# A hybrid attention and pooling layer on eight cores: each core owns token blocks c and c+8 instead of 256 neighbouring tokens

### What does this kernel compute?

```python
h = rmsnorm(x, norm_mix_pre); proj = h @ w_in          # u_pool 512, q 512, k 512, v 512
pool_out = multiscale_pool(u_pool, w_pool)             # trailing means minus the token, per-group linear

def stick_breaking_attention(q, k, v):                 # per block of 128 queries
    z = einsum('bhqd,bhkd->bhqk', qi, kf) * scale
    causal = key_pos[None, :] < q_pos[:, None]
    log_1m_beta = where(causal, log_sigmoid(-z), 0.0)
    stick = cumsum(log_1m_beta, axis=3, reverse=True) - log_1m_beta
    a = where(causal, exp(log_sigmoid(z) + stick), 0.0)
    return einsum('bhqk,bhkd->bhqd', a, vf)

merged = concat([rms_normalize(pool_out) * pool_scale, rms_normalize(attn_out) * attn_scale])
x = x + rmsnorm(merged @ w_out, norm_mix_post)
h = rmsnorm(x, norm_ffn_pre)
up = causal_depthwise_conv(h @ w_up, conv_w, conv_b)   # 3 taps
gate, val = up[..., :D_FF], up[..., D_FF:]
x = x + rmsnorm((silu(gate) * val) @ w_down, norm_ffn_post)
```

### Which lines change?

A core now owns block c and block c+8 of 128 tokens. In the core's frame block c+8 ends the 2048 tokens, and block c ends the first 1024. So in groups 0 to 3 only the nearer block meets the keys, and in groups 4 to 7 both do. With two separate blocks there are two halos; own tokens take 2 x 130 columns (258 before), and with the lead of the pooling 2 x 146 (274 before). The halo rows of both blocks share one unit for each group, now from group 0 on; their values are products with the weights standing still and 512 value columns moving, gathered in a tile of their own, and at the end they are transposed (item "H") and joined to the other outputs. In groups 0 to 3 the value products stream the high and low weights of one block as one operand of 2 x 128 columns, and VectorE adds the two halves. In these groups there are five steps in place of nine, so the pieces of the projections are larger, and keys come two pairs of heads to a step. The inverse norms of groups 1 to 7, which the keys are scaled by, were spread over the partitions with a product on TensorE ("R"); for them they are now stored to DRAM by the queue and loaded back with a broadcast. The columns of x of the far block are loaded and split in the first stage, for the queries.

```diff
...
+    home = (n_sub // 2, 0)
...
+    def near(g):
+        return range(blocks) if g >= home[0] else range(1, blocks)
     units = []
     for g in range(n_sub):
         for p in range(pairs):
-            for t in range(blocks):
-                units.append((g, p, t, (t + 1) * P if g == 0 else SUB))
-            if p == 0 and g > 0:
-                units.append((g, None, 0, SUB))
+            for t in near(g):
+                units.append((g, p, t, SUB))
+            if p == (0 if g > 0 else pairs - 1):
+                units.append((g, None, 0, SUB if g > 0 else P))
     n_units = len(units)
...
+    value_parts = [[(0, 2), (2, 4), (4, 6), (6, 8)]] * 2 + [[(0, 3), (3, 6), (6, 8)]] * 3
+    value_parts += [[(0, 2), (2, 4), (4, 6), (6, 7), (7, 8)]] * (n_sub - 6) + [[(0, 2), (2, 4), (4, 6), (6, 8)]]
     for s in range(1, n_sub):
-        work = [[("V", s, q)] for q in range(1 if s == 1 else 0, len(value_parts[s]))] + [[("K", s, p)] for p in range(pairs)]
-        if s >= 2:
-            work[-pairs].insert(0, ("R", s))
+        work = [[("V", s, q)] for q in range(1 if s == 1 else 0, len(value_parts[s]))]
         group = [u for u in range(n_units) if units[u][0] == s - 1]
+        if len(group) - len(work) < pairs:
+            work += [[("K", s, p), ("K", s, p + 1)] for p in range(0, pairs, 2)]
+        else:
+            work += [[("K", s, p)] for p in range(pairs)]
         if s == n_sub - 1:
             work.append([("U", 0)])
         assert len(work) == len(group)
         for j, u in enumerate(group):
             steps.append((s, j, work[j]))
...
+            if i // per == 1:
+                return rows[:, ctx // blocks - one:ctx // blocks].rearrange("(c p) t -> p c t", p=P)
...
+                def send_rstd(s):
+                    first = row_place(s)
+                    sp.wait_ge(recip_done, root_index[first] + 1)
+                    sp.dma_start(rstd_rows[s].rearrange("(b p) -> p b", p=P), stat[:, 2, first:first + blocks], allow_slow_non_contiguous=True).then_inc(rstd_out, 16)
+                def load_rstd(s):
+                    sp.wait_ge(rstd_out, 16 * s)
+                    if s >= 2:
+                        sp.wait_ge(kst_done, pairs * (s - 1))
+                    sp.dma_start(rstd_b[s % 2][:, :], rstd_rows[s].partition_broadcast(P)).then_inc(rstd_in, 16)
...
-                    dve.wait_ge(rstd_ready, s + 1)
+                    dve.wait_ge(*((rstd_in, 16 * s) if s else (rstd_ready, 1)))
...
-                        o = o_ps[v % 2][:, 0:heads * 2 * HALO].rearrange("p (h s j) -> p h s j", h=heads, s=2)
-                        dve.tensor_tensor(o_acc[:, :, 0:HALO], o_acc[:, :, 0:HALO], o[:, :, 0, :], ALU.add).then_inc(half_added, 1)
-                        dve.wait_ge(half_added, g + 1)
-                        dve.tensor_tensor(o_acc[:, :, 0:HALO], o_acc[:, :, 0:HALO], o[:, :, 1, :], ALU.add).then_inc(o_added, 1)
+                        o = o_ps[v % 2][0:2 * halo_rows, 0:d_attn]
+                        if g == 0:
+                            dve.tensor_copy(o_halo[:, :], o).then_inc(o_added, 1)
+                        else:
+                            dve.tensor_tensor(o_halo[:, :], o_halo[:, :], o, ALU.add).then_inc(o_added, 1)
                         return
-                    acc = o_acc[:, 2 * p:2 * p + 2, HALO:]
-                    o = o_ps[v % 2].rearrange("p (e q) -> p e q", e=2)
+                    if g >= home[0]:
+                        acc = o_acc[:, 2 * p:2 * p + 2, :]
+                        dve.wait_ge(cleared, 2)
+                        dve.tensor_tensor(acc, acc, o_ps[v % 2].rearrange("p (e q) -> p e q", e=2), ALU.add).then_inc(o_added, 1)
+                        return
+                    acc = o_acc[:, 2 * p:2 * p + 2, P:]
+                    o = o_ps[v % 2].rearrange("p (e s q) -> p e s q", e=2, s=2)
                     if g == 0:
-                        dve.tensor_copy(acc, o).then_inc(o_added, 1)
+                        dve.tensor_copy(acc, o[:, :, 0, :]).then_inc(part_added, 1)
                     else:
-                        dve.tensor_tensor(acc, acc, o, ALU.add).then_inc(o_added, 1)
+                        dve.tensor_tensor(acc, acc, o[:, :, 0, :], ALU.add).then_inc(part_added, 1)
+                    dve.wait_ge(part_added, pair_count[v] + 1)
+                    dve.tensor_tensor(acc, acc, o[:, :, 1, :], ALU.add).then_inc(o_added, 1)
...
+                def join_halo():
+                    dve.wait_ge(pj_ready, use_of[("H",)] + 1)
+                    sums = bank_at[use_of[("H",)]]
+                    for part in range(2):
+                        for e in range(2):
+                            first = part * halo_rows + HALO * e
+                            rows_in = sums[rows_of(e), first:first + n_q * (2 * halo_rows + 2 * HALO)].rearrange("q (p c) -> q p c", p=n_q)[:, :, 0:halo_rows]
+                            halo = rows_in.rearrange("q p (k j) -> q p k j", k=blocks)[:, :, ::-1, 0:HALO]
+                            to = a_f[rows_of(e), :, :].rearrange("q p (t c) -> q p t c", t=blocks)[:, :, :, 0:HALO]
+                            if part == 0:
+                                last = dve.tensor_copy(to, halo)
+                            else:
+                                last = dve.tensor_tensor(to, to, halo, ALU.add)
+                        last.then_inc(halo_joined, 1)
...
+                def query_tokens(part, k):
+                    near_at = (part * kc + k) * 2 * SUB + 2 * SUB - one
+                    far = far_at[part] + k * one
+                    first = x_all[:, near_at:near_at + one]
+                    return bass.AP(tensor=first.tensor, offset=first.offset, ap=[list(first.ap[0]), [far - near_at, blocks], [1, one]])
...
+                        at = slice(HALO + t * one, (t + 1) * one)
                         pe.matmul(z_ps[u % 2][:, first:first + w], q_hi[:, h, at], k_both[g % 2][:, h, 0:w], start=True, stop=False)
-                        if g == 0:
+                        if g == home[t]:
...
-                        for h in range(heads):
-                            for b in range(blocks):
-                                m = pe.matmul(o_ps[v % 2][:, h * 2 * HALO:(h + 1) * 2 * HALO], v_both[g % 2][:, b, h, :, :], haloT[:, b, h, :, :],
-                                              start=(b == 0), stop=(b == blocks - 1))
+                        nb = w // P
+                        for b in range(nb):
+                            for part in range(2):
+                                m = pe.matmul(o_ps[v % 2][0:2 * halo_rows, 0:d_attn], haloT[:, b, :, :], v_both[g % 2][:, b, :, part, :],
+                                              start=(b == 0 and part == 0), stop=(b == nb - 1 and part == 1))
                         m.then_inc(values_done, 1)
                         return
                     slot = wT[pair_count[v] % 2]
                     for e in range(2):
                         for b in range(blocks):
-                            first = b * P if g == 0 else 0
+                            to, values = o_ps[v % 2][:, e * SUB:(e + 1) * SUB], v_both[g % 2][:, b, 2 * p + e, :, :]
+                            if g < home[0]:
+                                m = pe.matmul(to, values, slot[:, e * blocks + b, :, P:], start=(b == 0), stop=(b == blocks - 1))
+                                continue
                             for part in range(2):
-                                m = pe.matmul(o_ps[v % 2][:, e * SUB + first:(e + 1) * SUB], v_both[g % 2][:, b, 2 * p + e, :, :],
-                                              slot[:, e * blocks + b, part, first:], start=(b == 0 and part == 0), stop=(b == blocks - 1 and part == 1))
+                                m = pe.matmul(to, values, slot[:, e * blocks + b, part, :],
+                                              start=(b == 0 and part == 0), stop=(b == blocks - 1 and part == 1))
...
+                def turn_halo():
+                    bank = start_use(use_of[("H",)])
+                    pe.wait_ge(o_added, halo_values[-1] + 1)
+                    for p in range(n_q):
+                        m = pe.transpose(bank[:, p * 2 * halo_rows:(p + 1) * 2 * halo_rows], o_halo[:, p * P:(p + 1) * P],
+                                         ident[0:2 * halo_rows, 0:2 * halo_rows])
...
-        rows = laid(padded[c * SUB:c * SUB + seq])
-        position = np.arange(c * SUB - HALO, (c + 1) * SUB)
+        rows = laid(padded[c * P:c * P + seq])
+        position = np.concatenate([np.arange(first - HALO, first + P) for first in (c * P, half + c * P)])
...
```

More of the change, by code:

```diff
@@ L38 @@
 POOL_LEAD = 16
+FILL = 576
 def as_f32(ap):
@@ L71, in build @@
     n_ff = a["w_up"].shape[0]
-    own = HALO + SUB
-    lead = POOL_LEAD + own
+    blocks = SUB // P
+    one = HALO + P
+    one_lead = POOL_LEAD + one
+    own, lead = blocks * one, blocks * one_lead
+    home = (n_sub // 2, 0)
     part_kc = d_pool // P
-    blocks = SUB // P
     scale = HEAD_DIM ** -0.5
```

(125 more changed lines are left out.)

274 lines of the change are left out of this document (147 added, 127 removed).

### Where does the old version spend its time?

How to read it: one execution, slowest core, us unless ns; L and a number is a source line. 1 busy time by engine, 2 the same in 40 slices (tenths; PEclk the granted TensorE clock), 3 DMA queues, 4 the chain that set the end, 5 groups by cost and what they waited for, 6 DMA issues and landing times.

```text
span 597.8 us, 10783 instructions; the slowest of 8 cores (593.8 to 597.8 us)
## 1 busy us (share of the span) xinstructions
PE 561.2 (94%) x3902; PEld 522.1 (87%) x3902; DVE 446.7 (75%) x732; ACT 369.0 (62%) x685; POOL 219.5 (37%) x331
## 2 busy tenths in 40 slices
PE   5999999999999999999988898779799999999996
PEld 4888898989989899898988787779799999988884
DVE  2588877678777787777888998988998777754444
ACT  4687678457684576844656667554857566643442
POOL 3005536344362543623327744530245343440000
PEclk9999899999999999999999889979899999999999
DMA  7962331013210122110153213818575555554511
GB/s 215 286 185 65 112 106 56 18 36 107 70 57 17 50 93 72 58 53 0 56 177 109 53 41 85 255 64 276 154 234 177 182 177 177 181 173 130 186 35 70
DMA packets 30323, 69.43 MB, mean 116 GB/s; under 512 B 2752, under 2 KB 13248, under 8 KB 30272
## 3 DMA queue, kind: packets, MB, share of 16 engines
q1 hardware_dynamic: 30272, 68.76, 37.2%
HBM read 67.70 MB, written 1.05 MB: 115 GB/s over the span
## 4 chain that ended last, share of the span: by engine, by line
PE 32%; DVE 9%; issue 3%; ACT 3%; DMA 2%; POOL 2%; SPq 0%; DVEq 0%; ACTq 0%; POOLq 0%
PE o_ps L1737 7%; PE wT_ps L1737 7%; PE pj_ps L1737 6%; PE pj_ps L1806 5%; PE z_ps L1806 5%; DMA up_f<-in_w_up 2%; DVE stick L1049 1%; DVE wo_lo L1113 1%; DVE xo_lo L960 1%; POOL run L1400 1%; DVE a_f L1119 1%; DVE x_own L1302 1%; POOL weight L1379 0%; DVE wT L1062 0%; ACT beta L707 0%
## 5 line engine op out<-in xcount | busy, mean ns | idle before, releaser
L1379 POOL TENSOR_TENSOR weight<-beta,stick 128x512 f32<-128x512 f32 (+2 forms) x71 | 74.3, 1046 | 163.0 <-issue 103.4
L1049 DVE TENSOR_TENSOR_SCAN stick<-z_ps,carry,beta 128x256 f32<-128x256 f32 (+1 forms) x128 | 86.7, 718 | 4.6 <-ACT z_ps L708 3.6
L1480 PE MATMUL pj_ps<-x_hi,wk_hi 128*128 128x256 f32 x224 | 65.8, 294 | 1.2 <-DVE v_both L991 1.2
L1481 PE MATMUL pj_ps<-x_lo,wk_hi 128*128 128x256 f32 x224 | 63.9, 285 | 0.0
L1482 PE MATMUL pj_ps<-x_hi,wk_lo 128*128 128x256 f32 x224 | 63.8, 285 | 0.0
L1464 POOL TENSOR_TENSOR f_f<-conv,conv 128x256 f32<-128x256 f32 x22 | 30.7, 1394 | 89.6 <-ACT conv L924 55.6
L722 ACT ACTIVATE wT<-wT_ps 128x512 fp32r<-128x512 f32 (+1 forms) x64 | 37.4, 585 | 32.7 <-PE wT_ps L1657 31.9
L1062 DVE TENSOR_TENSOR wT<-wT_ps,wT 128x512 fp32r<-128x512 f32 (+1 forms) x64 | 42.8, 669 | 13.0 <-ACT wT L722 12.0
L1362 POOL TENSOR_TENSOR x_lo<-x_f,x_hi 128x512 fp32r<-128x512 f32 (+2 forms) x30 | 36.0, 1200 | 38.4 <-ACT x_hi L644 38.4
L778 ACT ACTIVATE up_hi<-up_f 128x1024 fp32r<-128x1024 f32 x30 | 31.7, 1058 | 28.5 <-PE o_ps L1737 15.9
L1008 DVE TENSOR_TENSOR k_both<-kst,k_both 64x256 fp32r<-64x256 f32 x64 | 26.9, 420 | 27.5 <-ACT k_both L685 27.0
(11 more groups left out here) (321 smaller groups left out, 1753.6 us busy)
## 6 DMA issues: line engine op xcount, KB each, us to landing
up_f<-in_w_up SPq DMA_DIRECT2D x30, 512.0 KB, 4.7
xn<-in_x_rows SPq DMA_DIRECT2D x14, 512.0 KB, 3.5
up_f<-in_w_down SPq DMA_DIRECT2D x14, 512.0 KB, 4.5
x_f<-in_xT SPq DMA_DIRECT2D x24, 256.0 KB, 2.8
mix<-in_w_up SPq DMA_DIRECT2D x12, 512.0 KB, 4.2
wo_f<-in_w_out SPq DMA_DIRECT2D x16, 256.0 KB, 2.7
mix<-in_w_down SPq DMA_DIRECT2D x6, 512.0 KB, 4.5
w_st<-in_w_v SPq DMA_DIRECT2D x8, 256.0 KB, 7.3
```

What stands on the lines that cost most here:

```text
L1049: last = dve.tensor_tensor_scan(stick[u % 2][rows, e, SUB - w:SUB][:, ::-1], rest[:, ::-1], beta[u % 2][rows, e, 0:w], start, ALU.mult, AL ...
L1379: pool.tensor_tensor(unit_view(weight[u % 2], u, 0, w), unit_view(beta[u % 2], u, 0, w), unit_view(stick[u % 2], u, SUB - w + 1, w), ALU.m ...
L1480: pe.matmul(bank, w_hi, m_hi, start=first, stop=False)
L1481: pe.matmul(bank, w_hi, m_lo, start=False, stop=False)
```

### What were the times without the change?

| | us |
|---|---|
| median of 3 runs | 600.31 (599.94 to 604.71) |
| profiled execution, span | 597.8 |
| TensorE busy (PE) | 561.2 (94%) |
| VectorE busy (DVE) | 446.7 (75%) |
| ScalarE busy (ACT) | 369.0 (62%) |
| GpSimd busy (POOL) | 219.5 (37%) |

### What was predicted before the run?

TensorE was taken to bound the attention stage. Savings of 19 us (groups 1 to 3), 3 (group 0), 3.6 (halo) and about 2.5 (spreads), together 28, less costs of 2.5 and about 1.5, gave 576 us, range 568 to 588.

### Faster or slower?

Run time went up by 11.6%.

The changed kernel took 673.5 us (median of 6 runs, 667.9 to 684.1) against 600.1 us (median of 6). The ratio is 1.116, with a 95% interval of 1.110 to 1.122: 11.6% slower, where 576 us had been forecast. In three of these six runs one die was granted a lower clock than the other; the ratio, and every ratio and time compared further on, comes from runs without that, which for the change means about 670 us (667.9, 672.2 and 672.3).

What follows compares the result with a forecast made beforehand.

Steps and rivals of the forecast that it cites:

- the price of the trip: Norms to DRAM and back before each group's keys: about 3 us each way, mostly hidden by steps of 4 to 6 us.
- The prediction's own way to a slower kernel: Both norm trips, about 3 us each, exposed in all seven groups: 42 us outweigh the 28, 618 us; slower had chance 0.03.
- the saved work on TensorE: Key groups 1 to 3: fewer scores, transposes, value and halo products give back 6.3 us each, or 19 us.
- the halo products: Each key group: sixteen products of 1.93 us become four of 512 columns, 0.9 us less; late groups save 3.6 us.
- the spread: Late key groups: six spreads of the norms leave TensorE, saving about 2.5 us.
- that no other engine becomes the limit: Attention stage: time leaving TensorE leaves the end; VectorE, busy 28.95 of 38 us, stays below TensorE in early groups.
- group 0: First key group: 3 us of gain, as its first block had half-wide scores and it had no halo unit.
- The far x columns: Kernel start: 0.53 MB more to load at 210 GB/s, a cost of 2.5 us.
- Groups 6 and 7: Among the late groups, which together save 3.6 us of halo products and about 2.5 us of six spreads.

### Why was the prediction wrong?

**The main cause.** Seven small stores made the kernel slower. The change sends the 256 inverse norms of a key group from 128 partitions to DRAM as 256 separate pieces of 4 bytes, from all eight cores. With the same trip and as many bytes, but in two pieces of 512 bytes from two partitions (and one wait of the queue a key later), the kernel took 602.4 us; with the 4-byte pieces about 670 us. That is about 67 us by the shape of seven 1 KB transfers. Of these, about 35 us do not depend on anybody waiting for the norms: with the norms spread on TensorE the kernel took 609.8 us, and 645 us when the unused stores were issued as well. There a store took 13.5 to 18.1 us to land on the profiled core. That the other 32 us come from the keys' wait for the late norms is argued from the difference and from the changed kernel's trace, where VectorE waits 39.2 us for the loaded norms. Behind the second store of the changed kernel, from 115 to 136 us, the core moved 27 GB/s with its DMA engines 87% busy. The 128 packets of 4 KB that carry the rows of x took 2.1 us each on average there, the longest 9.9 us, against 0.16 us (median) in quiet stretches. The Trainium skill, "DMA: Bandwidth & Descriptors", Specifications, states 512 bytes as the least transfer for line rate and a read-modify-write below it, and its section Rules for kernel authors says that a non-contiguous last dimension becomes one descriptor for each element. The trace agrees with the second: the changed kernel has 4912 packets under 512 bytes and the one with two-piece stores 3022, and seven stores of 256 pieces make 1792 of the 1890 between them. By that page fewer and longer pieces are the cure, and the runs agree, with about 67 us; that a read-modify-write is the mechanism no run here shows, nor which of the number, the length and the source of the pieces counts.

**The clock: a small part.** With the same 3625 matmuls TensorE was busy for 562.3 us on the slowest core of the change and for 542.2 us on the slowest with the two-piece stores. Most of these 20 us can't be put down to the stores. Cores 0, 1, 6 and 7 of the change were granted 0.81 of the clock for 115 to 146 us of this execution, as on core 0:

```profile
206.00:249.00 43.00, 40.62 (x241) 37.12 (x240) 22.36 (x45) 17.50 (x37) 11.27 (x19) 0.81 0.16 29
```

Cores 2 to 5 never were, and there TensorE was busy for 546 to 548 us, some 8 us more than the 536 to 543 us of the eight cores with two-piece stores. In another execution, of 667.9 us, all cores of the change had a mean granted clock of 0.92 to 0.93. What all eight cores share is idle time of TensorE: 104 to 114 us, against 56 to 65 us with the two-piece stores. The 8 us come from matmuls at the lower of the two levels, 1.2 GHz in place of 2.4, which was granted after TensorE had stood idle: after the stand from 88 to 101 us, products of 256 columns followed each other every 0.21 us until 105.8 us, and then every 0.12 us.

**The step that failed: the price of the trip.** The prediction took each half of the trip for about 3 us, without a row for it, and thought that the steps hid most of it. The columns and rows of x do land in 2.8 and 3.5 us (medians) in the profile before, but those are large loads and not 4-byte pieces. In the change 9 to 16 us passed from a store to the load that needs it, and the loads landed in 12.8 us (median) in place of 4.1. The prediction's own way to a slower kernel, both halves exposed in all seven groups at 618 us, had the right suspect and too small a size, 42 us where about 67 were measured: it counted only those who wait for the norms, not the transfers of x that share the DMA engines, which are about 35 us of it. The trip as such was rightly thought to be hidden: with the cheap store VectorE waited only 1.1 us for the norms, and the kernel was 7 us faster than with the product on TensorE (602.4 against 609.8 us), not counting what it would cost to bring the norms onto two partitions first, which wasn't measured.

**The step that held: the saved work on TensorE.** The forecast was 6.3 us for each of groups 1 to 3. With the cheap store these three groups took 97.7 us in place of 112.2, 4.8 us each, and in the kernel that also loads some rows of x earlier 94.6 us, 5.9 us each. Group 5, where both blocks meet the keys, gained 1.4 us where 0.9 for the halo products and about 0.4 for the spread had been put. One reading in that sum was a duration, the 1.93 us of the sixteen halo products; from their start to the next one's it is 1.79 us, a slip of 0.1 us.

**The step that failed second: that no other engine becomes the limit.** The prediction compared busy times by stretch (VectorE 28.95 of 38 us) and concluded that TensorE would stay the pace. Even with the 4-byte stores cured the kernel stood at 602.4 us, not 576. Half as many units in group 0 means that the queries of each head pair are needed in every step and not in every second one, and TensorE waited 7.8 us for their low parts on VectorE: group 0 took 41.0 us and not 34.0, where 3 us of gain had been put. Leaving these low parts out of two pairs brought it to 32.5. In group 4 the rows of x for later norms were issued behind x columns whose buffer was not yet free; ScalarE stood 7.4 us before them, which held up its copying of the projected values out of PSUM, and TensorE waited 6.6 us for those. With one load moved ahead the stretch fell from 44.8 to 38.7 us. Both are matters of when something is needed, which a busy share doesn't show.

**Smaller terms.** The far x columns were put at 2.5 us by their bytes at 210 GB/s; the first score came 5 to 8 us later on the slowest cores. Groups 6 and 7, put at 2 to 3 us of gain, lost 1 to 2. Against the forecast these two make some 10 us of the 14 between 590 and 576 us; they were not isolated, and the second is no larger than what a stretch moved between two executions.

### What carries over to other kernels?

Before moving a small vector through DRAM, count its pieces and not its bytes: one value from each partition is one 4-byte piece each, and beside its own landing time it held up, here, the large loads that share the DMA engines. Lay it out on one or two partitions first, or keep the product that spreads it. When a change takes work out of a stage whose other tasks stay (queries, norms, loads), list what each remaining step now needs and by when; a saving on the busiest engine is paid out only as far as those arrive sooner too.

### What did the runs show of the hardware that was not expected?

Seven 1 KB stores in 4-byte pieces, unused and unwaited, made a 610 us kernel about 35 us longer; from 4 to 14 us after one of them the core moved 7 GB/s. The 4-byte packets themselves look harmless: those of the changed kernel's second store took 7 to 9 ns each and all began within 1.2 us of its issue, yet 9.5 us passed until the load that waits for it could be issued. Where that time goes, no run here shows. A wait of the issuing queue for them cost nothing more (643 us with it, 645 without). A broadcast load of the same 1 KB to 128 partitions landed in 4.1 us behind a two-piece store and in 12.8 us behind a 256-piece one.
